# Rows of the last expert pair kept on chip and added by one-hot products of 32 rows

**Trace summary.** The page is one execution under the profiler, slowest core; times in us unless marked ns, Lnnn a source line. Parts: engine busy times, 40 slices in busy tenths (PEclk is TensorE's granted clock), DMA queues, the critical chain, the costliest instruction groups (busy, mean ns, idle before and its releaser), DMA issues.

```text
span 968.7 us, 19856 instructions
## 1 busy us (share of the span) xinstructions
PE 861.6 (89%) x7522; PEld 619.7 (64%) x7522; DVE 463.4 (48%) x955; ACT 320.2 (33%) x527; POOL 246.8 (25%) x381
## 2 busy tenths in 40 slices
PE   1799989998999998998999999948999969999952
PEld 0398868865777776776666687735777635555521
DVE  3644752002362555463132589674455543465428
ACT  1442312124343434333021411163345431354314
POOL 2177810000110000000000030014556635556440
PEclk9899998899999998999999997958999989999977
DMA  9977684432060302052020431299999999999762
GB/s 307 405 249 269 237 288 192 174 130 98 19 112 23 141 12 98 25 193 87 1 87 1 169 157 44 81 399 403 407 408 407 408 408 407 407 407 408 280 228 108
DMA packets 65240, 210.30 MB, mean 217 GB/s; under 512 B 8166, under 2 KB 8556, under 8 KB 62124
## 3 DMA queue, kind: packets, MB, share of 16 engines
q1 hardware_dynamic: 51536, 175.55, 47.5%
q0 software_dynamic: 9888, 29.16, 9.0%
q10 hardware_dynamic: 3772, 5.00, 1.6%
HBM read 189.71 MB, written 19.98 MB: 216 GB/s over the span
## 4 chain that ended last, share of the span: by engine, by line
PE 68%; DMA 14%; DVE 8%; SPq 4%; ACT 3%; issue 2%; ACTq 0%; POOL 0%; DVEq 0%; POOLq 0%
PE ps L1737 25%; PE ps L1989 10%; PE ps L1723 8%; DMA staged<-in_w_up 6%; PE ps L1650 6%; PE ps L1973 5%; SPq L657 3%; DMA ring<-in_w_mod 2%; PE ps L1848 2%; PE ps L1670 2%; DMA staged<-in_w_down 2%; PE ps L1791 1%; PE ps L2016 1%; DMA R_p<-in_w_mod 1%; DMA R_m<-in_ln_b 1%
## 5 line engine op out<-in xcount | busy, mean ns | idle before, releaser
L1989 PE MATMUL ps<-expert_w,R_p 128*32 128x256 f32 x3072 | 178.7, 384 | 16.6 <-DVE R_p L1544 16.0
L1989 PEld LDWEIGHTS ps<-expert_w,R_p 128*32 128x32 f32 x3072 | 104.9, 111 | 82.3 <-DVE R_p L1544 18.3
L1737 PE MATMUL ps<-w_hi,uT_hi 128*128 128x512 f32 x320 | 134.7, 421 | 8.2 <-ACT R_x L983 5.1
L1737 PE MATMUL ps<-w_lo,uT_hi 128*128 128x512 f32 x320 | 128.0, 400 | 0.0
L1213 DVE TENSOR_TENSOR w_lo<-ring,w_hi 128x1024 fp32r<-128x1024 f32 x52 | 67.5, 1328 | 117.8 <-ACT w_hi L886 117.0
L1044 ACT COPY expert_w<-staged 128x1024 f32 (+1 forms) x87 | 86.6, 1045 | 21.2 <-DMA staged<-in_w_up 7.3
L1973 PE MATMUL ps<-expert_w,R_p 128*32 128x256 f32 x1536 | 92.0, 379 | 0.7 <-ACT R_p L1077 0.7
L1564 DVE COPY expert_w<-staged 128x1024 f32 x105 | 69.5, 696 | 46.9 <-PE ps L1989 16.8
L1737 PEld LDWEIGHTS ps<-w_hi,uT_hi 128*128 128x128 f32 x320 | 61.4, 192 | 25.4 <-ACT R_x L983 6.3
L1973 PEld LDWEIGHTS ps<-expert_w,R_p 128*32 128x32 f32 x1536 | 52.6, 110 | 31.2 <-DVE small L1598 1.1
L1737 PEld LDWEIGHTS ps<-w_lo,uT_hi 128*128 128x128 f32 x320 | 61.4, 192 | 14.6
(11 more groups left out here) (348 smaller groups left out, 1379.4 us busy)
## 6 DMA issues: line engine op xcount, KB each, us to landing
staged<-in_w_up SPq DMA_DIRECT2D x128, 512.0 KB
staged<-in_w_down SPq DMA_DIRECT2D x64, 512.0 KB
ring<-in_w_in SPq DMA_DIRECT2D x11, 2048.0 KB, 8.0
R_d<-in_w_mod SPq DMA_DIRECT2D x13, 1024.0 KB, 5.9
ring<-in_w_mod SPq DMA_DIRECT2D x8, 1024.0 KB, 20.7
y_slots<-R_s ACTq DMA_DIRECT2D x1, 4608.0 KB, 18.7
ring<-in_w_out SPq DMA_DIRECT2D x2, 2048.0 KB, 7.6
R_p<-in_w_mod SPq DMA_DIRECT2D x3, 1024.0 KB, 6.6
```

What stands on the lines that cost most here:

```text
L1737: i = mm(out, parts(k)[a][:, tok(j)], w[b][:, k], start=(k == 0 and a + b == 0), stop=(k == KD - 1 and b == 1))
L1989: m = mm(ps[SUB * g:SUB * (g + 1), i, 0:256], xT[i][:, SUB * k:SUB * (k + 1)], expert_w[:, k, 256 * g:256 * (g + 1)], start=(k == 0), stop ...
```

**Starting point.**

| | before |
|---|---|
| time, median of 3 | 972.28 us (969.25 to 972.73) |
| profiled execution | 970.55 us, span 968.7 us |
| TensorE busy | 861.6 us (89%) |
| VectorE, ScalarE, GpSimd busy | 463.4, 320.2, 246.8 us |
| chain that ended last | PE 68%, DMA 14%, DVE 8%, SPq 4%, ACT 3% |
| DMA share, 895 to 909 us | 1.03 of the engines, 406 GB/s |
| last down product on TensorE | 919.03 us, for 1.93 us |
| GpSimd's wait for the last stores | 4.03 us, until 924.80 us |
| last VectorE instruction | 964.35 us, for 1.28 us |

**Computes.**

```python
def _hier_moe(u, w_r1, b_r1, w_r2, b_r2, w_up, w_down):
    ...
    e_val, e_idx = lax.top_k(fine_sel, TOP_K_INNER)          # two experts per token
    e_w = jax.nn.softmax(e_val, axis=-1) * g_val
    expert = g_idx * EXP_PER_GROUP + e_idx
    dense_w = jnp.einsum("nk,nke->ne", e_w, jax.nn.one_hot(expert, N_EXPERTS, dtype=F32))
    hid = jnp.einsum("nd,edf->nef", xt, w_up)
    a, b = jnp.split(hid, 2, axis=-1)
    hid = jax.nn.silu(a) * b * dense_w[:, :, None].astype(xt.dtype)
    y = jnp.einsum("nef,efd->nd", hid, w_down)
...
# in _layer
x = _layer_norm(DEEPNORM_ALPHA * x + gate2 * _hier_moe(u2, w_r1, b_r1, w_r2, b_r2, w_up, w_down), ln2_g, ln2_b)
```

**Patch.** The two sub-tiles of the last pair are no longer stored to `y_slots`: they stay in `y_sb`. For each token tile and each of the two sub-tiles VectorE makes a table (`late_hot`, token x place in the sub-tile, one weight or zero in each row, repeated in the four column groups) during the first pair; TensorE transposes the ten tables ahead of the last pair, and ScalarE copies them out of PSUM (`late_w`). The diagonals get weight zero for a row in the last pair, and its slot index becomes 0. GpSimd waits for the stores of all pairs but the last and then issues the same ten gathers. To each tile's sum eight products with 32 contraction rows and 256 columns are added, two for each of the four column groups. The diagonals are made after the first pair's second sub-tile instead of before the pair loop, and `slot_idx` is filled with the tables.

```diff
         sub_exp = R_s[:, (LAST + 1) * NE:(LAST + 1) * (NE + 1)]
         change, pair_word, pair_cmp = (numer_flat[:, i * (LAST + 1):(i + 1) * (LAST + 1)] for i in range(3))
         o_sig = decays[:, :, :].rearrange("p h d -> p (h d)")
+
+        late_hot = [(R_s[:, m * P:(m + 1) * P] if m < 8 else k_flat[:, (m - 8) * P:(m - 7) * P]) for m in range(2 * NT)]
+        late_w = [(lat_flat[:, m * P:(m + 1) * P] if m < 8 else k_flat[:, (m - 6) * P:(m - 5) * P]) for m in range(2 * NT)]
 
         groups = ["b0", "b1", "b2", "b3", "p4", "p5", "p6", "p7", "p45", "p67"]
         full = {g: sem(f"full_{g}") for g in groups}
...
                 for i in range(2):
                     next_gather(2 * pair + 3 + i, 1 - i)
                     store_rows(2 * pair + i, 1 - i)
-            for i in range(2):
-                store_rows(2 * last + i, 1 - i)
+            store_rows(2 * last, 1)
             pool.wait_ge(S["gathered0"], 16 * last + 32)
-
-            pool.wait_ge(S["y_stored0"], 16 * last + 32)
+            for q in range(KD + KF):
+                copied(pool, q, NE - 2)
+
+            pool.wait_ge(S["y_stored0"], 16 * last + 16)
             pool.wait_ge(S["y_stored1"], 16 * last + 16)
-            pool.wait_ge(S["y_last"], 64)
+            pool.wait_ge(S["late_tables"], 1)
             nc.gpsimd.tensor_tensor(pool_scratch_end, const("one"), const("one"), ALU.add)
 
             for j in range(NT):
...
                 for i in range(2):
                     sub_tile(pair, i, word)
             word = pair_word_of(last)
+            for m, (out, n) in enumerate(((lat_flat[:, 0:BW], BW), (lat_flat[:, BW:2 * BW], BW), (k_flat[:, 2 * P:4 * P], 2 * P))):
+                take(act, ("late_hot", m))
+                release(nc.scalar.copy(out, bank(3 + m)[:, 0:n]), ("late_hot", m))
             for i in range(2):
                 sub_tile(last, i, word, last=True)
 
             evict(2 * last + 1, 1, last + 1, "y_last_ready")
-            act.wait_ge(S["y_last_ready"], 1)
-            for g in range(4):
-                act.dma_start(y_slots[bass.ds(2 * SUB * last + SUB, SUB), g * 256:(g + 1) * 256], y_sb[1][SUB * g:SUB * (g + 1), :]
-                              ).then_inc(S["y_last"], 16)
 
             for j in range(NT):
                 yp = y_pair[j][:, 1]
...
                 nc.vector.tensor_copy(*by_group(q, src)).then_inc(S[copied_by[q][0]], 1)
 
             dve.wait_ge(S["weights_ready"], 1)
-            for s in range(2):
+
+            def late_tables():
+
+                ch(ts(pairs_64, m3[:, 0:1], -1.0, 2.0 * SUB, ALU.add, ALU.mult))
+                ch(ts(late_rel, slot, pairs_64, None, ALU.subtract))
+                ch(ts(w_early, late_rel, 0.0, None, ALU.is_lt))
+                tt(slot_idx[:].rearrange("p (s j) -> p s j", s=2), slot, w_early, ALU.mult).then_inc(S["late_tables"], 1)
+                ch(tt(w_early, w_early, w12, ALU.mult), wait=False)
+                ch(ts(late_in[:, 1], late_rel, float(SUB), None, ALU.is_ge), wait=False)
+                ch(ts(late_in[:, 0], late_rel, 0.0, None, ALU.is_ge))
+                ch(tt(late_in[:, 0], late_in[:, 0], late_in[:, 1], ALU.subtract))
+
+                for c_, a in ((0, late_rel), (1, w12)):
+                    ch(tt(late_prod, late_in, a.rearrange("p (i s) j -> p i s j", i=1).to_broadcast([P, 2, 2, NT]), ALU.mult))
+                    ch(tt(late_sum[:, c_], late_prod[:, :, 0], late_prod[:, :, 1], ALU.add))
+                ch(ts(late_sum[:, 0, 0], late_sum[:, 0, 0], IOTA0, None, ALU.add), wait=False)
+                ch(ts(late_sum[:, 0, 1], late_sum[:, 0, 1], IOTA0 - SUB, None, ALU.add))
+
+            def late_rows(i):
+
                 for j in range(NT):
-                    ts(w_diag[:, s * NT + j], ident, w12[:, s, j:j + 1], None, ALU.mult).then_inc(S["diag_ready"], 1)
+                    ts(late_hot[i * NT + j], const("iota"), late_sum[:, 0, i, j:j + 1], late_sum[:, 1, i, j:j + 1], ALU.is_equal, ALU.mult
+                       ).then_inc(S["diag_ready"], 1)
+
+            def diagonals(s):
+
+                for j in range(NT):
+                    ts(w_diag[:, s * NT + j], ident, w_early[:, s, j:j + 1], None, ALU.mult).then_inc(S["diag_ready"], 1)
 
             def sub_tile(pair, i, word, first=False, last=False):
                 s = 2 * pair + i
...
             dve.wait_ge(S["plan_ready"], 1)
             last = dve.value_load(plan[0:1, MAXP + 1:MAXP + 2], min_val=NE // 2 - 1, max_val=MAXP - 1)
             word = pair_word_of(0)
-            for i in range(2):
-                sub_tile(0, i, word, first=True)
+            sub_tile(0, 0, word, first=True)
+            late_tables()
+            sub_tile(0, 1, word, first=True)
+            late_rows(0)
+            late_rows(1)
+            diagonals(0)
+            diagonals(1)
             with dve.Fori(1, last) as pair:
                 word = pair_word_of(pair)
                 for i in range(2):
...
 
                 yp = y_pair[j][:, 0]
                 b0 = PAIR_BANK[j]
-                dve.wait_ge(S["pair_sum"], j + 1)
+                dve.wait_ge(S["pair_sum"], 4 * (j + 1))
                 tt(yp.rearrange("p (b n) -> p b n", b=2), ps[:, b0:b0 + 2, :],
                    ROW2["gate2_0" if j == 0 else "gate2_1"].rearrange("p (b n) -> p b n", b=2), ALU.mult).then_inc(S["pair_read"], 1)
                 dve.wait_ge(S["pair_read"], j + 1)
...
             with pe.Fori(1, last) as pair:
                 for i in range(2):
                     sub_tile(pair, i)
+            pe.wait_ge(S["diag_ready"], 2 * NT)
+            for m in range(2 * NT):
+                i = tr(bank(3 + m // 4)[:, (m % 4) * P:(m % 4 + 1) * P], late_hot[m], ident)
+                if m % 4 == 3 or m == 2 * NT - 1:
+                    filled(i, ("late_hot", m // 4))
             for i in range(2):
                 sub_tile(last, i)
             pe.wait_ge(S["late"], 2 * last + 2)
             down_product(2 * last + 1, 1)
 
-            pe.wait_ge(S["diag_ready"], 2 * NT)
+            pe.wait_ge(S["diag_ready"], 4 * NT)
+            for m in range(3):
+                was_read(pe, ("late_hot", m))
             for j in range(NT):
                 pe.wait_ge(pair_loaded[j], 32)
                 if j == NT - 1:
                     pe.wait_ge(S["pair_read"], 1)
+                b0 = PAIR_BANK[j]
                 for n in range(2):
                     for s in range(2):
-                        i = mm(bank(PAIR_BANK[j] + n), w_diag[:, s * NT + j], y_pair[j][:, s, n * BW:(n + 1) * BW],
-                               start=(s == 0), stop=(s == 1))
-                i.then_inc(S["pair_sum"], 1)
+                        mm(bank(b0 + n), w_diag[:, s * NT + j], y_pair[j][:, s, n * BW:(n + 1) * BW], start=(s == 0), stop=False)
+                if j == 0:
+                    pe.wait_ge(S["y_last_ready"], 1)
+                for n, g in enumerate((0, 2, 1, 3)):
+                    rows_g = slice(SUB * g, SUB * (g + 1))
+                    if g % 2:
+                        pe.wait_ge(S["pair_sum"], 4 * j + n - 1)
+                    for i in range(2):
+                        m = mm(bank(b0 + g // 2)[:, (g % 2) * 256:(g % 2 + 1) * 256], late_w[i * NT + j][rows_g, :], y_sb[i][rows_g, :],
+                               start=False, stop=(i == 1 and g % 2 == 1))
+                    m.then_inc(S["pair_sum"], 1)
 
 
 _INS = ["x_prompt", "x_sample", "c", "state_C", "state_n", "state_m", "c_ctx", "ln_in_g", "ln_in_b", "w_mod", "b_mod",
```

More of the change, by code:

```diff
@@ L41 @@
 BW = 512
+IOTA0 = -32.0
 ROWS = 36
@@ L186, in plan_psum @@
     fill("slots", "b1")
+    for m, group in enumerate(("b3", "p4", "p5")):
+        fill(("late_hot", m), group)
     return fills
@@ L422, in backbone @@
         w12 = cols(10).rearrange("p (s j) -> p s j", s=2)
+        late_rel, w_early = (cols(10).rearrange("p (s j) -> p s j", s=2) for _ in range(2))
+        late_in, late_prod = (cols(20).rearrange("p (i s j) -> p i s j", i=2, s=2) for _ in range(2))
+        late_sum = cols(20).rearrange("p (c i j) -> p c i j", c=2, i=2)
+        pairs_64 = cols(1)
         pool_scratch = cols(2)
@@ L434, in backbone @@
         numer_flat = numer[:, :, :].rearrange("p h d -> p (h d)")
+        k_flat = k_weighted[:, :, :].rearrange("p a n -> p (a n)")
         cond_wide = k_weighted[:, 2:4, :].rearrange("p a (b m) -> p (a b) m", m=32)
@@ L463, in backbone @@
             "wr_loaded", "out_half", "u2_half", "u2_spread", "x1_ready", "x_back", "x_back_late", "x_loaded", "x_loaded1", "x_ready", "x_spilled",
-            "xT_ready", "xn_ready", "y_ready", "y_idx_col", "late", "y_last_ready", "y_last", "y_stored0", "y_stored1", "up_by_act", "up_by_dve", "down_by_act", "down_by_dve", "ya_ready", "zeros_stored")}
+            "xT_ready", "xn_ready", "y_ready", "y_idx_col", "late", "y_last_ready", "late_tables", "y_stored0", "y_stored1", "up_by_act", "up_by_dve", "down_by_act", "down_by_dve", "ya_ready", "zeros_stored")}
```

(5 more changed lines are left out.)

**Forecast.** The tail was taken as the bound: first sum at 928 us, 27.5 us of sums to 955.5, then residual 2.4, finishes 8 and store 3, ending at 969 to 969.5 against 968.7; predicted time 973 us, range 965 to 981.

**After the run.** New time over old: 1.0046, so close to no change.

| | before | changed |
|---|---|---|
| time, median of 10 | 971.46 us (968.66 to 973.21) | 975.02 us (972.53 to 979.54) |
| ratio to before, 95% interval | | 1.0046 (1.0025 to 1.0067) |
| profiled execution, span | 970.55, 968.7 us | 978.0, 976.2 us |
| TensorE busy | 861.6 us (89%) | 879.3 us (90%) |

The changed kernel is slower by 0.46%, 3.6 us by the medians. The profiled execution of it lies 3 us above its median, so its sum of differences is larger than that of the medians.

The account below looks back on a forecast made before the run.

Parts of the forecast that it names:

- The gain ahead of the sums: Between last down product and first sum: without the last stores, gathers start earlier; first sum about 928 instead of 932.69, 4.7 us won.
- The transposes: On TensorE ahead of the last pair: ten 128x128 fp32 transposes at about 0.21 us each, 2 us without slack.
- The 32-row products: In the token sums: two overlap at a time, a tile takes 5.5 us against VectorE's 5.1, TensorE becomes the bound.
- the tables on VectorE move into the stage that the stream paces and cost nothing: In the stage paced by the weight stream: VectorE's work on the tables there costs nothing.
- The rival of 981 us: In the token sums: 32-row products don't overlap, 7.3 us a tile, sums end near 964.5; slower overall had chance 0.26.

**Why the total came out near the forecast, and which steps missed.**

**The outcome.** The prediction was 973 us with a range of 965 to 981 and "within 0.5%" as the likeliest; measured were 975.02 us and 1.0046 (1.0025 to 1.0067), slower by just under 0.5%. The main cause of the outcome is that the gathers start 7.7 us earlier behind the expert products, but the 32-row products lengthen the stretch from the first sum to VectorE's end by 8.9 us. The preparation, VectorE's rows and diagonals and TensorE's transposes, adds 4.5 us by one pair of kernels and 1.8 us by another (from the ratios). With the products left out the kernel took 966.35 us (0.9947), with the preparation moved behind the last pair 971.12 us (1.000), with both 963.89 us (0.9928).

| kernel | last down product starts | first gather | first sum | VectorE ends | median, us |
|---|---|---|---|---|---|
| before | 919.03 | 925.51 | 932.69 | 965.63 | 971.46 |
| changed | 925.38 | 924.16 | 931.25 | 973.09 | 975.02 |
| products left out | 921.41 | 920.20 | 926.91 | 961.07 | 966.35 |
| preparation behind | 919.04 | 917.84 | 924.39 | 966.43 | 971.12 |
| both | 920.63 | 919.41 | 926.27 | 959.37 | 963.89 |
| gathers held back | 923.57 | 926.85 | 933.41 | 976.12 | 980.30 |
| VectorE's preparation in the kernel before | 921.74 | 928.22 | 934.96 | 969.16 | 972.45 |

The times of a row are those of one profiled execution. For the changed kernel it lies 3.0 us above the median, for VectorE's preparation alone 2.8 us, for the others within 1 us.

**What was luck.** The forecast's sum was 4.7 us won ahead of the first sum, 5.0 us lost behind it (37.9 us to VectorE's end instead of 32.9), and nothing for VectorE's preparation. Measured were 6.5 us won (7.7 less the 1.24 us of transposes), 8.9 us lost, and between 0.6 and 3.2 us for VectorE's preparation (the 1.8 and 4.5 us less 1.24 us; put alone into the kernel before it cost 2.0 us). The first error runs against the other two, so the total came nearer than the steps did.

**The gain ahead of the sums: right, a little too small.** The forecast had the first sum 4.7 us earlier, 2 us of transposes taken off 6.7 us. The measured distance (start to start) from the last down product to the first gather fell from +6.48 to -1.22 us, 7.7 us, in all four kernels with early gathers. The term that was mis-sized is the landing of the last store that is left: it was put at 2.5 us behind its issue, a guess, and GpSimd waited 1.56 us for it, which is the 1 us between 6.7 and 7.7. With the gathers held back until the last eviction, which starts them 4.5 us later, the kernel took 980.30 us (1.0092), 4.5 us more by the ratios.

**The transposes: right in kind, mis-sized.** Ten 128x128 fp32 transposes were taken at two passes each, 2 us. They took 1.24 us on the chain, one instruction of 0.12 us each, against 0.43 us for each pass of 512 columns. Two passes of 128 columns would be 0.21 us, an estimate from the 0.43 us of 512 columns, so the transposes ran 1.7 times as fast as plain products would by it. The Trainium skill, "TensorE: Matmul & The Clock Gate", section Terms, names a transpose mode on trn2 that is four times faster for fp32; this trace agrees in direction and shows the 1.7.

**The 32-row products: right that they overlap two at a time, and that TensorE becomes the bound; the sums were put too short.** A tile was taken at 5.5 us and measured 5.93: 3.63 for the full-height part (3.43 before) and 2.30 for the sixteen 32-row passes, which one after another would take 16 x 0.21 = 3.4 us. The sums were put at five equal tiles, 27.5 us, and took 31.2 us (931.25 to 962.45): 2.1 us of the difference are the tile's size, and 1.5 us the first tile, whose full-height part took 5.17 us. The forecast had no term for that, though the sums before took 18.93 us and not five times 3.43. VectorE's steps on each tile's sum show where the 8.9 us are lost (start, us, engine, line; changed kernel, with ScalarE's last step on the first tile's statistics, then before):

```profile
938.82 1.23 DVE L1662 TENSOR_TENSOR ring<-ps,ring 128x1024 f32<-128x1024 f32 x1 [14.50 <-PE ps L2071]
...
944.68 1.22 DVE L1662 TENSOR_TENSOR ring<-ps,ring 128x1024 f32<-128x1024 f32 x1 [3.38 <-PE ps L2071]
...
945.31 0.29 ACT L1136 ACTIVATE small<-small,consts 128x1 f32<-128x1 f32 x1
...
950.61 1.22 DVE L1662 TENSOR_TENSOR ring<-ps,ring 128x1024 f32<-128x1024 f32 x1 [3.45 <-PE ps L2071]
...
962.47 1.22 DVE L1662 TENSOR_TENSOR ring<-ps,ring 128x1024 f32<-128x1024 f32 x1 [0.73 <-PE ps L2071]
```

```profile
938.00 1.23 DVE L1623 TENSOR_TENSOR ring<-ps,ring 128x1024 f32<-128x1024 f32 x1 [20.02 <-PE ps L2016]
...
941.36 1.23 DVE L1623 TENSOR_TENSOR ring<-ps,ring 128x1024 f32<-128x1024 f32 x1 [0.88 <-PE ps L2016]
...
944.79 1.23 DVE L1623 TENSOR_TENSOR ring<-ps,ring 128x1024 f32<-128x1024 f32 x1 [0.95 <-PE ps L2016]
...
955.02 1.22 DVE L1623 TENSOR_TENSOR ring<-ps,ring 128x1024 f32<-128x1024 f32 x1
```

Before, VectorE waited for TensorE at the second and third tile too (0.88 and 0.95 us), and only from the fourth on did it set the pace, 5.1 us a tile. So the first three tiles lose nearly all by which TensorE takes longer, 2.3, 2.5 and 2.5 us, and the last two only 0.8 us each (5.93 against 5.1). That makes the 8.9 us. From its step on the last tile's sum to its end VectorE takes the same 10.6 us in both kernels.

VectorE's order was left as it was: its program takes the third tile's sum before it finishes the first tile. In the changed kernel ScalarE's statistics of the first tile are ready at 945.60 us, and VectorE stands idle from 947.16 to 950.61 us, while one finish takes 2.8 us. With each finish one place earlier in its order VectorE would end some 2.4 us earlier, an estimate from the times of this trace; no run tried it.

Sixteen passes in 2.30 instead of 3.4 us are a factor of 1.5, although groups run two at a time. The Trainium skill, "TensorEngine Tiling (Array Packing)", section Gotcha 1: PSUM Pressure, says that different row tiles can't use the same PSUM bank at the same time and that software has to order them. The kernel's order fits that (two groups to two banks, then a wait, then the other two); no run here tried all four at once.

**The step that failed: "the tables on VectorE move into the stage that the stream paces and cost nothing".** The stage as a whole is paced by the stream, but in the kernel before TensorE is busy in every microsecond from 675 to 750 us, with the stream at 407 GB/s at the same time. VectorE's 4.6 us of one-hot rows and diagonals came between two sub-tiles and delayed its weight copies and the next sub-tile's rows. TensorE lost about 2 us there (the fourth up product starts 6.81 us behind the third instead of 5.18, and it waits once more, 0.28 us, before its end), and had no slack to win them back. The pieces were then copied out of the staging buffers later: between 650 and 760 us the queue that issues the stream waited 39.7 us for ScalarE's copies in the changed kernel and 30.0 to 31.2 us in the three others with this work in the first pair, against 24.9 us before and 21.8 us with the preparation moved behind the last pair. So the stream slowed (TensorE's busy us and instructions, then the other engines', granted clock, DMA share, GB/s; changed kernel, then before):

```profile
700.00:732.00 32.00, 32.00 (x600) 19.23 (x595) 15.77 (x44) 11.82 (x22) 17.33 (x37) 1.00 0.95 367
```

```profile
700.00:732.00 32.00, 32.00 (x600) 23.25 (x593) 16.86 (x45) 13.35 (x22) 18.30 (x37) 1.00 1.03 408
```

TensorE is busy for all 32 us in both, and the DMA share falls from 1.03 to 0.95. With the preparation moved behind the last pair it was 408 GB/s again. In the three other kernels with this work in the first pair it was 390 to 393 GB/s, so that the 367 belong in part to the one execution. With VectorE's preparation put alone into the kernel before, the time was 972.45 us (1.0021, 1.0006 to 1.0037), 2.0 us by the ratio. The transposes added their 1.24 us just ahead of the last pair. That one profiled execution of the changed kernel also starts its first up product 2.07 us later than before (658.68 against 656.61), and the product takes 6.56 us, where the kernel that only holds the gathers back, the same up to there, took 5.34 and the kernel before 4.96.

**The rival of 981 us.** It needed 7.3 us a tile, with no overlap of the 32-row products. The measured 5.93 us excludes it.

**What to carry to other kernels.**

A transfer taken off the tail is worth what the engines behind it leave of it: here 7.7 us of waiting for stores were bought with 2.5 us more per tile on TensorE (5.93 against 3.43). Its slack against VectorE's 5.1 us a tile was there only behind the third of the five tiles, so 8.9 us were lost. Slack of an engine has to be read tile by tile, and not as one difference of two paces. Preparation that seems free in a stream-bound stage should be set against the engine that is busy in just those microseconds, and against the copies that free the stream's buffers; behind the last pair, where TensorE waited for the gathers anyway, the same work left the kernel at 971.12 us, level with before.

**What the runs showed of the hardware that was not expected.**

The first token tile's eight full-height passes took 5.17 us in the changed kernel and 5.37 us with the preparation moved behind the last pair, which puts the transposes directly ahead, against 3.63 us for the later ones. TensorE had idled for 11.7 us before the sums in the kernel before, 3.94 us in the changed one and 2.01 us with the preparation behind, and the first tile's sum ran at a low mean granted clock in all of them (0.71 in the first two). The rows are those of the last of these kernels, for the first tile's sum and what followed:

```profile
924.39:929.70 5.31, 5.31 (x9) 2.01 (x9) 0.00 (x0) 0.00 (x0) 4.09 (x5) 0.68 0.95 360
...
929.70:955.80 26.10, 25.85 (x113) 13.16 (x112) 15.09 (x14) 12.82 (x25) 0.42 (x1) 1.00 0.24 97
```

The mean granted clock of 0.68 in the first stretch lies between the two levels (1.2 and 2.4 GHz, shares 0.5 and 1.00), and from then on it is 1.00. In the stretch ahead (921 to 924.39 us, transposes and a wait) it was still 1.00, and the clock fell as the sums began; in the kernel before it fell during the wait, to 0.50 from 926 us on. A shorter wait won no clock back. From the start of the first tile's sum to VectorE's first step on it (or to the end of its full-height part, where 32-row products follow), these were lost against a later tile, by the wait ahead:

| kernel | wait, us | lost, us |
|---|---|---|
| preparation behind the last pair | 2.01 | 1.7 |
| both edits | 2.30 | 2.0 |
| products left out | 3.57 | 3.1 |
| changed | 3.94 | 1.5 |
| gathers held back | 7.91 | 2.4 |
| VectorE's preparation alone in the kernel before | 11.28 | 3.1 |
| before | 11.73 | 1.9 |

Each line is one execution, and the loss of 1.5 to 3.1 us doesn't follow the length of the wait. What sets it stays open.
